# Neighbourhood attention in 8 by 8 query tiles with two heads in one stationary

### Which function is being tuned?

```python
def neighborhood_attention(q, k, v, rpb):
    kh = min(WIN_ROWS, R)                                   # 8
    row_start = jnp.clip(rows - kh // 2, 0, R - kh)
    row_idx = row_start[:, None] + jnp.arange(kh)[None, :]
    col_start = jnp.clip(cols - WIN_COLS // 2, 0, GRID_W - WIN_COLS)
    in_win = (cols[None, :] >= col_start[:, None]) & (cols[None, :] < col_start[:, None] + WIN_COLS)
    qg = q.reshape(B, R, GRID_W, H, Dh)
    kg = k.reshape(B, R, GRID_W, H, Dh)[:, row_idx]
    vg = v.reshape(B, R, GRID_W, H, Dh)[:, row_idx]
    scores = jnp.einsum('brqhd,brikhd->bhrqik', qg, kg).astype(jnp.float32) * (Dh ** -0.5)
    scores = scores + bias[None].astype(jnp.float32)
    scores = jnp.where(in_win[:, None, :], scores, -jnp.inf)
    probs = jax.nn.softmax(scores, axis=(-2, -1)).astype(v.dtype)
    out = jnp.einsum('bhrqik,brikhd->brqhd', probs, vg)
```

### Which lines change?

The tiles become 8 by 8 queries. Two heads of 64 queries each fill the 128 columns of the stationary; in each column half the 64 rows of the other head are zero, and GpSimd writes this padded copy of q. A step (128 per layer as before) handles one tile and four heads, in two score matmuls. Keys come in groups of 8 columns by all rows of the window, and a tile uses two or three such groups (240 or 360 keys for the inner rows, where before it was 360 or 480). The exponential is written in place in float32; VectorE multiplies with the inverse sum into bfloat16 one step later, ahead of the bias add of that step, and the transposes follow a further step later. V is now the stationary and the transposed probabilities move, so that the result comes out with channels on the partitions; VectorE then gates it from PSUM, in two instructions per tile, every two steps. The division per tile and the transposes of the result are gone. The layouts of q and of the gates in DRAM become plain, V is loaded once per row block, and the projection of this branch reads its input without the reordering of the tiles.

```diff
+def col_groups(c):
+
+    return max(c - 1, 0), min(c + 1, 7) + 1
+
+
+NKMAX = 360
+TYPES = [(rb, c) for rb in (0, 1, 7) for c in (0, 1, 7)]
+
+
+def row_class(rb):
+    return 0 if rb == 0 else 2 if rb == 7 else 1
+
+
+def col_class(c):
+    return 0 if c == 0 else 2 if c == 7 else 1
+
+
+def unit(p):
+
+    rb, c, hf = p // 16, p // 2 % 8, p % 2
+    return rb, c, hf, *col_groups(c)
...
+    tabs = [AR.bf(4 * n) for n in (240, NKMAX, 240)]
+    ss = [AR.f32(2 * NKMAX) for _ in range(3)]
+    Pn = [AR.bf(NKMAX) for _ in range(6)]
     Kw = [AR.bf(4 * 960) for _ in range(2)]
-    Vw = [AR.bf(2048).rearrange("p (a c) -> p a c", a=4) for _ in range(2)]
-    qt = [AR.bf(512) for _ in range(3)]
-    gt = [AR.bf(512) for _ in range(3)]
-    P = [AR.bf(512) for _ in range(6)]
-    PT = [AR.bf(1024) for _ in range(2)]
-    ob = AR.bf(512)
+    Vw = [AR.bf(4096).rearrange("p (j c) -> p j c", j=8) for _ in range(2)]
+    qt = AR.bf(2048).rearrange("p (h r c) -> p h r c", h=4, r=8)
+    qz = [AR.bf(512).rearrange("p (h a r c) -> p h a r c", h=4, a=2, r=8) for _ in range(4)]
+    gt = [AR.bf(2048), SB[:, W0 + 36 * KB:W0 + 40 * KB]]
+    PT = [AR.bf(768) for _ in range(2)]
...
     def pe_scores(e, l, p):
-        t, hp = p // 4, p % 4
-        rb, ct = t // 4, t % 4
-        r0, nr = row_window(rb)
-        c0, w = col_window(ct)
+        rb, c, hf, j0, j1 = unit(p)
+        nr = row_window(rb)[1]
         if p % 16 == 0:
             e.wait_ge(s_ak[rb % 2], 16 * (l * 4 + rb // 2 + 1))
-        if hp == 0:
-            e.wait_ge(s_aq[t % 3], 16 * aq_count(l, t))
+        if hf == 0:
+            e.wait_ge(s_qz, 2 * (l * 64 + p // 2 + 1))
         if p:
             e.wait_ge(s_R, 2 * (l * 128 + p) - 1)
         else:
             e.wait_ge(s_cx, 64 * (l + 1))
-        kw = Kw[rb % 2][:, 0:4 * nr * 64].rearrange("p (g r c) -> p g r c", g=4, c=64)
+        kw = Kw[rb % 2][:, 0:4 * nr * 64].rearrange("p (g r j c) -> p g j r c", g=4, j=8, c=8)
+        q = qz[p // 2 % 4].rearrange("p h a r c -> p h (a r c)")
         for h in range(2):
-            e.matmul(bank(4 + h)[:, 0:nr * w].rearrange("p (r c) -> p r c", c=w),
-                     lhsT=qt[t % 3][64 * h:64 * h + 64, hp * 128:(hp + 1) * 128],
-                     rhs=kw[64 * h:64 * h + 64, hp, :, c0:c0 + w], start=True, stop=True).then_inc(s_Q, 1)
+            e.matmul(bank(4 + h)[:, 0:(j1 - j0) * nr * 8].rearrange("p (j r c) -> p j r c", r=nr, c=8), lhsT=q[:, 2 * hf + h],
+                     rhs=kw[:, 2 * hf + h, j0:j1], start=True, stop=True).then_inc(s_Q, 1)
     def pe_p_transposes(e, l, p):
-        rb, ct = p // 16, p // 4 % 4
-        nr, w = row_window(rb)[1], col_window(ct)[1]
-        e.wait_ge(s_E, 2 * (l * 128 + p + 1))
+        rb, c, hf, j0, j1 = unit(p)
+        n = row_window(rb)[1] * 8
+        e.wait_ge(s_N, 2 * (l * 128 + p + 1))
         if p:
             e.wait_ge(s_TC, l * 128 + p)
         else:
             e.wait_ge(s_ca, 56 * (l + 1))
             e.wait_ge(s_cd, 112 * (l + 1))
-        if p >= 5:
-            e.wait_ge(s_K3, l * 32 + (p - 1) // 4)
-        R = key_rows(ct)
         for h in range(2):
-            for c in range((nr + R - 1) // R):
-                k = 4 * h + c
-                ins = e.transpose(out=bankb(6)[0:R * w, k * 128:(k + 1) * 128], in_=P[(2 * p + h) % 6][:, R * w * c:R * w * (c + 1)], identity=ident)
+            for j in range(j1 - j0):
+                k = 3 * h + j
+                ins = e.transpose(out=bankb(6)[0:n, k * 128:(k + 1) * 128], in_=Pn[(2 * p + h) % 6][:, n * j:n * (j + 1)], identity=ident)
         ins.then_inc(s_T, 1)
     def pe_pv(e, l, p):
-        t, hp = p // 4, p % 4
-        nr, w = row_window(t // 4)[1], col_window(t % 4)[1]
+        rb, c, hf, j0, j1 = unit(p)
+        t = p // 2
+        n = row_window(rb)[1] * 8
         e.wait_ge(s_TC, l * 128 + p + 1)
-        if hp == 0:
-            e.wait_ge(s_av[t % 2], 16 * av_count(l, t))
+        if p % 16 == 0:
+            e.wait_ge(s_av[rb % 2], 16 * av_count(l, rb))
+        if hf == 0:
             if t:
-                e.wait_ge(s_O, 2 * (l * 32 + t))
+                e.wait_ge(s_K3, 2 * (l * 64 + t))
             else:
                 e.wait_ge(s_ca, 56 * (l + 1))
                 e.wait_ge(s_cd, 112 * (l + 1))
-        R = key_rows(t % 4)
-        nch = (nr + R - 1) // R
         for h in range(2):
-            hd = 2 * hp + h
-            for c in range(nch):
-                kk = w * min(R, nr - R * c)
-                ins = e.matmul(bank(7)[:, hd * 64:(hd + 1) * 64], lhsT=PT[p % 2][0:kk, (4 * h + c) * 128:(4 * h + c + 1) * 128],
-                               rhs=Vw[t % 2][0:kk, c, hd * 64:(hd + 1) * 64], start=(c == 0), stop=(c == nch - 1))
+            hp = 2 * hf + h
+            for j in range(j1 - j0):
+                k = 3 * h + j
+                ins = e.matmul(bank(7)[:, hp * 128:(hp + 1) * 128], lhsT=Vw[rb % 2][0:n, j0 + j, hp * 128:(hp + 1) * 128],
+                               rhs=PT[p % 2][0:n, k * 128:(k + 1) * 128], start=(j == 0), stop=(j == j1 - j0 - 1))
         ins.then_inc(s_PV, 1)
-
-    def pe_o_transposes(e, l, t):
-        e.wait_ge(s_O, 2 * (l * 32 + t + 1))
-        e.wait_ge(s_TC, l * 128 + min(4 * t + 5, 128))
-        if t:
-            e.wait_ge(s_K3, l * 32 + t)
-        for g in range(4):
-            ins = e.transpose(out=bankb(6)[:, g * 128:(g + 1) * 128], in_=ob[:, g * 128:(g + 1) * 128], identity=ident)
-        ins.then_inc(s_K2, 1)
...
-                if 2 <= t[2] <= 129:
-                    pe_pv(e, t[1], t[2] - 2)
-                if t[2] % 4 == 2 and t[2] >= 6:
-                    pe_o_transposes(e, t[1], (t[2] - 6) // 4)
+                if 3 <= t[2] <= 130:
+                    pe_pv(e, t[1], t[2] - 3)
...
     def act_exp(e, l, p):
-        t = p // 4
-        nk = row_window(t // 4)[1] * col_window(t % 4)[1]
-        if t >= 2:
-            e.wait_ge(s_O, 2 * (l * 32 + t - 2) + 1)
-        if p >= 3:
-            e.wait_ge(s_T, l * 128 + p - 2)
-        else:
-            e.wait_ge(s_pz, 6 * (l + 1))
+        rb, c, hf, j0, j1 = unit(p)
+        nk = (j1 - j0) * row_window(rb)[1] * 8
+        if l or p >= 4:
+            e.wait_ge(s_N, 2 * (l * 128 + p - 3))
         for h in range(2):
-            hd = 2 * (p % 4) + h
-            k = (2 * p + h) % 4
             e.wait_ge(s_R, 2 * (l * 128 + p) + 2)
-            e.activation(out=P[(2 * p + h) % 6][:, 0:nk], in_=ss[p % 2][:, h * nk:(h + 1) * nk], func=AF.Exp, bias=mn[:, k:k + 1],
-                         accum_out=sums[:, (t % 2) * 8 + hd:(t % 2) * 8 + hd + 1]).then_inc(s_E, 1)
+            s = ss[p % 3][:, h * nk:(h + 1) * nk]
+            k = 2 * (p % 3) + h
+            k2 = 2 * (p % 4) + h
+            e.activation(out=s, in_=s, func=AF.Exp, bias=mn[:, k:k + 1], accum_out=sums[:, k2:k2 + 1]).then_inc(s_E, 1)
...
     def dve_bias_scores(e, l, p):
-        t = p // 4
-        nk = row_window(t // 4)[1] * col_window(t % 4)[1]
-        if p >= 2:
-            e.wait_ge(s_E, 2 * (l * 128 + p - 1))
+        rb, c, hf, j0, j1 = unit(p)
+        nk = (j1 - j0) * row_window(rb)[1] * 8
+        if p >= 3:
+            e.wait_ge(s_N, 2 * (l * 128 + p - 2))
         elif p == 0:
             conv_over(e, l)
             if l:
-                e.wait_ge(s_E, 256 * l)
-            for k in range(6):
-                e.memset(P[k], 0.0).then_inc(s_pz, 1)
-        j = tab_of(t)
-        e.wait_ge(s_at[j % 3], 16 * at_count(l, j))
+                e.wait_ge(s_N, 256 * l)
+        ct = col_class(c)
+        e.wait_ge(s_at[ct], 16 * (l * 3 + row_class(rb) + 1))
         e.wait_ge(s_Q, 2 * (l * 128 + p) + 2)
         src = PSF[:, 2048:3072].rearrange("p (h k) -> p h k", h=2)[:, :, 0:nk]
-        o = 2 * (p % 4) * nk
-        biased = ss[p % 2][:, 0:2 * nk].rearrange("p (h k) -> p h k", h=2)
-        e.tensor_tensor(out=biased, in0=src, in1=tabs[j % 3][:, o:o + 2 * nk].rearrange("p (h k) -> p h k", h=2), op=ALU.add).then_inc(s_R, 1)
+        biased = ss[p % 3][:, 0:2 * nk].rearrange("p (h k) -> p h k", h=2)
+        tab = tabs[ct].rearrange("p (h k) -> p h k", h=4)[:, 2 * hf:2 * hf + 2, 0:nk]
+        e.tensor_tensor(out=biased, in0=src, in1=tab, op=ALU.add).then_inc(s_R, 1)
         e.wait_ge(s_R, 2 * (l * 128 + p) + 1)
-        e.tensor_reduce(out=mn[:, (p % 2) * 2:(p % 2) * 2 + 2], in_=biased, axis=mybir.AxisListType.X, op=ALU.max, negate=True).then_inc(s_R, 1)
+        e.tensor_reduce(out=mn[:, (p % 3) * 2:(p % 3) * 2 + 2], in_=biased, axis=mybir.AxisListType.X, op=ALU.max, negate=True).then_inc(s_R, 1)
+
+    def dve_normalise(e, l, p):
+        rb, c, hf, j0, j1 = unit(p)
+        nk = (j1 - j0) * row_window(rb)[1] * 8
+        e.wait_ge(s_E, 2 * (l * 128 + p + 1))
+        r = rec[:, 2 * (p % 2):2 * (p % 2) + 2]
+        if l or p >= 2:
+            e.wait_ge(s_N, 2 * (l * 128 + p - 1))
+        e.reciprocal(out=r, in_=sums[:, 2 * (p % 4):2 * (p % 4) + 2]).then_inc(s_rp, 1)
+        e.wait_ge(s_rp, l * 128 + p + 1)
+        if p >= 3:
```

(141 more changed lines are left out.)

86 lines of the change are left out of this document (32 added, 54 removed).

### What does the profiler show before the change?

One profiled execution on the slowest core, in us unless ns is written; L12 is line 12 of the kernel. 1 busy time (PEld: TensorE's weight loads), 2 busy tenths in 40 slices (PEclk: granted clock), 3 DMA queues, 4 the chain that ended last, 5 costly groups with the idle time before them and its releaser, 6 DMA issues.

```text
span 3563.7 us, 68604 instructions; the slowest of 8 cores (3542.0 to 3564.5 us)
## 1 busy us (share of the span) xinstructions
PE 3421.9 (96%) x20926; PEld 1681.0 (47%) x21298; DVE 1999.3 (56%) x3079; ACT 1581.3 (44%) x3003; POOL 225.8 (6%) x422
## 2 busy tenths in 40 slices
PE   6999999998999999999999999999999999999998
PEld 3455544444555445444444555444444544454443
DVE  3326753465777777345523267435667777763555
ACT  4523324564666665223330133255556666652222
POOL 1101110000000000001100011000000000000111
PEclk9999999999999999999999999999999999999999
DMA  8541055668664757644453201656595757555444
GB/s 179 175 101 36 31 118 109 129 140 186 168 170 154 179 144 165 186 128 160 142 143 101 66 31 42 127 105 143 131 211 159 175 145 171 149 150 166 152 157 158
DMA packets 314029, 488.26 MB, mean 137 GB/s; under 512 B 21360, under 2 KB 239696, under 8 KB 311376
## 3 DMA queue, kind: packets, MB, share of 16 engines
q1 hardware_dynamic: 228656, 416.61, 39.6%
q0 software_dynamic: 85024, 67.25, 13.7%
HBM read 416.77 MB, written 134.25 MB: 155 GB/s over the span
## 4 chain that ended last, share of the span: by engine, by line
PE 84%; DVE 5%; DMA 5%; issue 4%; ACT 1%; SPq 0%; DVEq 0%; POOL 0%; ACTq 0%; POOLq 0%
PE ps L814 16%; PE ps L836 14%; PE ps L825 8%; PE ps L828 6%; PE ps L1021 6%; PE ps L799 5%; PE ps L805 5%; PE ps L927 3%; PE ps L832 3%; PE ps L802 3%; PE ps L809 3%; PE ps L977 3%; PE ps L997 2%; PE ps L958 2%; DMA sb<-ys_d 2%
## 5 line engine op out<-in xcount | busy, mean ns | idle before, releaser
L1093 ACT ACTIVATE sb<-ps 128x512 bf16<-128x512 f32 x832 | 494.5, 596 | 1100.5 <-PE ps L814 412.3
L814 PE MATMUL ps<-sb 128*128 128x512 bf16 x2932 | 710.4, 381 | 10.9 <-issue 5.1
L836 PE MATMUL ps<-sb 128*128 128x512 bf16 x2964 | 678.4, 379 | 13.2 <-issue 8.4
L836 PEld LDWEIGHTS ps<-sb 128*128 128x128 bf16 x3072 | 291.2, 98 | 345.2 <-issue 25.0
L814 PEld LDWEIGHTS ps<-sb 128*128 128x128 bf16 x3072 | 289.6, 98 | 342.9 <-issue 21.1
L825 PE MATMUL ps<-sb 128*128 128x512 bf16 x1506 | 393.7, 382 | 16.0 <-DMA sb<-ys_d 13.2
L1195 ACT ACTIVATE sb<-sb 128x360 bf16<-128x360 f32 (+5 forms) x512 | 315.3, 618 | 143.6 <-DVE sb L1417 141.1
L1415 DVE TENSOR_TENSOR sb<-ps,sb 128x960 f32<-128x960 f32 (+5 forms) x256 | 250.7, 979 | 161.0 <-PE ps L958 160.0
L1417 DVE TENSOR_REDUCE sb<-sb 128x2 f32<-128x960 f32 (+5 forms) x256 | 250.1, 977 | 26.8 <-DVE sb L1415 0.5
L828 PE MATMUL ps<-sb 128*128 128x512 bf16 x995 | 239.1, 379 | 1.5
L805 PE MATMUL ps<-sb 128*128 128x512 bf16 x1024 | 234.4, 386 | 1.9 <-ACT sb L1108 0.8
(11 more groups left out here) (113 smaller groups left out, 3872.1 us busy)
## 6 DMA issues: line engine op xcount, KB each, us to landing
sb<-ys_d SPq DMA_DIRECT2D x208, 512.0 KB, 5.1
sb<-x SPq DMA_DIRECT2D x96, 512.0 KB, 4.4
sb<-hc_d SPq DMA_DIRECT2D x64, 540.0 KB, 9.6
ys_d<-sb SPq DMA_DIRECT2D x64, 512.0 KB, 3.5
sb<-w_in POOLq DMA_DIRECT2D x24, 1024.0 KB, 14.1
acc_d<-sb SPq DMA_DIRECT2D x64, 256.0 KB, 3.6
sb<-acc_d SPq DMA_DIRECT2D x16, 1024.0 KB, 6.4
x<-sb SPq DMA_DIRECT2D x32, 512.0 KB, 5.4
```

The lines of the kernel that those rows point to most:

```text
L814: ins = e.matmul(out, lhsT=wl[:, k, p["d_"] * 128:(p["d_"] + 1) * 128], rhs=hT[:, k, cols], start=(k == 0), stop=(k == 7))
L836: ins = e.matmul(out, lhsT=w[:, k, g * 128:(g + 1) * 128], rhs=hT[:, k, cols], start=(k == 0), stop=(k == 7))
L1093: e.activation(out=th[p["th"]], in_=src, func=AF.Tanh, scale=0.5).then_inc(s_za, 1)
```

### How long did it take before?

| What | Before |
|---|---|
| time, median of 3 runs | 3562.76 us |
| span of the profiled execution | 3563.7 us on core 0 |
| PE, DVE, ACT, POOL busy in the span | 3421.9, 1999.3, 1581.3, 225.8 us |
| idle time of PE at core 3 by releaser, largest | 39.4 us at L849, 14.3 us at L825 (DMA) |
| stretch 1120 to 1280 us of core 3, inside attention: PE, DVE, ACT, POOL busy | 156.82, 120.66, 98.70, 4.93 us |
| starts of the scores of five steps running, core 0 | 1202.25, 1206.19, 1210.58, 1216.00, 1219.67 us |
| L1195, reading of the accumulated sum, beside each exponential | 188 ns mean, x512 |

### What happened to the run time?

Change in run time: -0.42%.

The changed kernel takes 3553.96 us against 3562.76 us before, medians of seven runs each; the ratio is 0.9958, 95% interval 0.9946 to 0.9970: 0.4% faster, a small change, but beyond the measurement's uncertainty. (Every ratio here leaves out the runs in which a die ran at a lower clock, three of the seven of each kernel, and the medians of the other four are 3545.6 and 3562.0 us.) The profiled execution spans 3544.3 us. The median span of the eight cores fell from 3555.0 us, half way between 3550.6 and 3559.3, to 3534.5 us.

A forecast was written before the change was run, and what follows sets the result against it. TensorE was taken to bound attention (156.82 of 160 us busy) unless another engine holds it up. Its work summed to +2 us, waits behind VectorE were charged 38 us, giving 3600 us, range 3535 to 3690.

The forecast's parts named there:

- VectorE's added work: VectorE in the attention stretch: +0.6 to +0.9 us a step of 4.4 us, busy share from 75% to about 90%.
- TensorE gains nothing, +2 us in sum: TensorE's attention work: changes in scores, transposes, result transposes and V products cancel to +2 us.
- The padded scores: Score matmuls on TensorE: run one behind the other, about 0.33 us a pair against 0.26, fewer keys; about +7 us over 256 pairs.
- The V products: Products with V on TensorE: fall to 1408 but move 128 columns, about 0.06 us each, 84 for 52 us: +32 us.
- The transposes: Transposes on TensorE ahead of the V products: fall from 1728 to 1408 at 0.068 us each, -22 us.
- those of the result: The 256 transposes of the attention result on TensorE go: -15 us.
- Bias add and maximum: VectorE's work on the scores: loses a fifth, -92 us.
- gates: VectorE's finer gating of the result: adds 80 us.
- the normalisation: VectorE's multiplication of the probabilities by the inverse sums: adds 170 to 250 us.
- a loop within a step: Normalise, add, maximum, two exponentials, normalise: some 4.3 to 4.7 us with hand-overs against steps of 4.4 us.
- blocked dense evictions and full banks: VectorE, in order, blocks dense evictions, four banks fill, TensorE waits: charged 0.15 us a step, 38 us; 0.5 not excluded.
- The prediction's way to the other side: Float32 normalisation much faster than maximum, loop keeps slack, lighter ScalarE and V loads remove waits: about 3545 us; over 2% faster 0.06.

### Why was the prediction wrong?

The forecast was 3600 us, 1% slower, with a range from 3535 to 3690; the kernel took 3553.96 us against 3562.76 before and was 0.4% faster (ratio 0.9958, 0.9946 to 0.9970). The direction is wrong. That the time lies in the range is luck: two gains of 45 and some 20 us were missed, and the loss behind VectorE was put too low.

The main cause of the outcome: three things nearly cancel. The new tiles took 43 us of work off TensorE in attention (265.1 to 221.7 us, by the distances between the starts of its instructions). The V product, moved one step back from its transposes, took away waits for ScalarE's copy: done alone in the kernel before, it brought the ratio 0.9944, some 20 us, and undone alone in the changed kernel it made it 1.0071 of before. Against both stands VectorE's added work: with the normalisation cut to 8 of its 192 to 360 elements and nothing else changed, VectorE had 71 us less to do, the kernel took 3498.3 us, 0.980 of before (0.9726 to 0.9874), and TensorE's waits in attention fell from 73.3 to 26.5 us. So some 50 us of the 63 that the change earned were spent waiting for VectorE, and 16 us were left in the attention stretch.

Step by step:

- "TensorE gains nothing, +2 us in sum" is the step that failed, by 45 us, and most of it in one term. The padded scores, two full-height matmuls one behind the other in place of a pair of 64 rows side by side, were put at +7 us and came to -27: 3 us in their own distances and 24 in the hand-over in front of them. The prediction read off the trace that a half-height pair takes 0.26 us until the next matmul, which holds the cost of leaving, but not that the last transpose ahead of it took 152 ns instead of 56; it spread that over all transposes, at 0.068 us each. With the padding put into the kernel before alone, that hand-over fell to 56 ns: 24 us over 252 steps. The padded pair was also put too dear, at 0.33 us for 360 columns, where two of them take 0.31. The Trainium skill, page TensorEngine Tiling (Array Packing), section Key Properties, states that changing the tiling mode drains TensorE; this trace agrees, with 96 ns on entering and 103 on leaving.
- The same cost sat in a second term. The V products were put at +32 us and came to +15: 0.055 us for 128 columns as against 0.036 before, where the prediction had taken 0.06 and 0.03. Most of the products before take 0.029 us, but 64 of them have 24 or 48 rows and cost some 95 ns more on entering and 101 on leaving, 12.5 us in sum. The transposes were put at -22 and came to -18, those of the result at -15 and came to -14.
- The later V product was in no term of the sum. The trace before shows it: where only a four-matmul group stands between the transposes and the V product, it starts 461 ns after the last of the group instead of 216, 82 times. The profile's wait rows hide most of this, since the last matmul of the group is still in the array then.
- VectorE's added work was forecast at 144 to 224 us in sum and sized roughly well: its rows grew by 150 us, and its busy time, in which overlapping instructions count once, by 127. Bias add and maximum -92 us forecast, 500.8 to 409.3 measured; gates +80 forecast, 26.8 to 106.9 measured; the normalisation 183 us, in the lower part of the 170 to 250 forecast. By the forms, 360 elements take 425 ns and 240 take 355, so 0.58 ns each, where the maximum's 903 ns for 720 and 653 for 480 are 1.04 each. The Trainium skill, page VectorE: DVE Perf Modes, section The perf-mode tier table, gives a tensor_scalar from float32 in SBUF the double rate and a reduction the single one; the trace agrees. VectorE's share in the stretch was forecast at about 90% and is 86%.
- The wait that this costs was charged at 38 us, and the run with the shortened normalisation prices a part of VectorE's work, 71 us of it, at 46 to 56. The reason given for it, a loop within a step (normalise, add, maximum, exponentials, normalise), is not what the runs show: with the normalisation placed behind the maximum, which cuts the loop and leaves the work, VectorE's idle time behind the exponentials went from 42.9 us to nothing, but the ratio was 0.9993 and TensorE's waits 78.3 us, only in another place. TensorE, 97% busy, waits for an engine that is 86% busy; the likely reason, read from the order of the work and not tried, is that VectorE works in a fixed order on items that others release, and that what it does late holds up three waits of TensorE. The path that the prediction named, blocked dense evictions and full banks, did not come about: dense matmuls behind dense ones lost at most 1.2 us a core in attention, and the waits stood before scores, transposes and V products.
- The prediction's way to the other side, about 3545 us, asked for a normalisation much faster than the maximum, a loop with slack, and a lighter ScalarE and fewer V loads that remove waits. The first came true, the second didn't, and the third is not what removed the waits: with the V product put back by one step, a copy of 740 ns instead of 881 still left 62.0 us of TensorE's waits for it on core 3.

One more part of the loss is a lower clock. On core 3 VectorE waited 7.2 us for a table of biases that GpSimd's queue had issued behind a 2 MB load of weights, TensorE stood for 5.8 us, and the granted clock from 1369 to 1376 us was 0.53 of full, near the 1.2 GHz level, where the same stretch before ran at 1.00. The mean granted clock of the cores fell from 0.9963 to 0.9939, at most 8 us over the span. This part was not tried by itself.

What stays open: how far the 50 us come from the amount of VectorE's work and how far from the normalisation's place between exponentials and transposes, since the run that took work away also made that way shorter; what the rest of VectorE's added work costs; and why the swapped order is the worse by 10 to 20 us.

### What carries over to other kernels?

Price a small matmul by the distance between starts on both sides of it, from the instruction before to the instruction after, and not by its own row: the cost of changing the array's height sits in its neighbours. The same holds for a short last chunk of rows in a product. Before work is moved from a saturated engine to one that is 75% busy in the same stretch, ask what of the saving will come back as waits; here VectorE got 0.5 us more a step, and taking 0.3 of them away again brought some 50 us, more than the 43 us of TensorE's work that the tiles saved. Count the steps between producer and consumer in the fixed order as a term of its own, for one step more or less moved this kernel by 0.6 to 1.1%.

### What did the hardware show that was not expected?

- Two half-height matmuls start 3 ns apart, and entering and leaving that mode costs 96 and about 103 ns. For 360 columns the full-height pair, one behind the other, costs less than the overlapping half-height pair (361 against 410 ns from the last transpose to the next matmul); for 480 columns both take 460. A product with V of 24 or 48 rows among products of 120 rows pays the same, 95 and 101 ns; one of 96 rows among products of 128 doesn't.
- The same elementwise time per element is not had from all VectorE instructions: 0.58 ns for the float32 normalisation, 1.04 ns for the bias add and the maximum of the same tile.
- GpSimd's padded copies took 961 ns for 256 elements on 128 partitions, with 243 us in sum, without a wait of TensorE for them in the trace of core 3.
- During a stop of TensorE of 5.8 us the granted clock fell: the 7 us from 3 us into the stop had 0.53 of full, and the first group of four matmuls of 512 columns took 1.91 us, where such a group takes 1.03.
